# Expert retrieval: gate products moved from columns to a spread tile, activations taken in groups of four

## The chip, the core and the metric

The kernel runs on one NeuronCore of a Trainium2 chip. The metric is the device time of one execution in microseconds. Five engines have queues of their own and meet only through semaphores: PE (TensorE, matmul), DVE (VectorE), ACT (ScalarE), POOL (GpSimd) and SP (SyncE, which only issues DMAs here). POOL issues the indirect DMAs, called gathers below. Everything is float32.

## The reference

Two layers of a decoder: gated DeltaNet, then latent attention, and behind each the same channel mixer, PEER, in which every token picks 128 experts out of 16,384. There are 512 prompt tokens and 8 sample tokens. The change lies in the mixer alone:

```python
q = (x2 @ w_q).reshape(T, PEER_HEADS, 2, PEER_HALF)                # 8 heads, two halves of 128
s = jnp.einsum('thpd,hpnd->thpn', q, sub_keys)
sv, si = lax.top_k(s, PEER_TOPK)                                   # 16 of 128, for each half
cand = (sv[:, :, 0, :, None] + sv[:, :, 1, None, :])               # 16 x 16 sums
top_s, top_i = lax.top_k(cand, PEER_TOPK)                          # 16 of 256
idx = take_along_axis(cidx, top_i)
gate = jax.nn.softmax(top_s, axis=-1)
...
h = jnp.einsum('td,ted->te', xb, u_tab[ib])                        # a dot product per token and expert
act = jax.nn.gelu(h, approximate=False) * gb
return jnp.einsum('te,ted->td', act, v_tab[ib])
```

## The kernel before

The program is written phase by phase: `load`, the first mixer, `peer` for layer 0, the second mixer, `peer` for layer 1, `store`. Each phase is a block in which every engine has its own instruction stream, written out by hand; the order in the code is the order on the engine, and each `after(engine, ...)` is a wait on a semaphore count.

In `peer` the work is cut into 32 **units**: 8 heads (h) times 4 tiles of 128 tokens (t = 0..3), unit u = 4h + t. A unit has 16 **candidates** (c = 0..15): the c-th chosen expert of each of the 128 tokens. For a candidate
- POOL gathers 128 rows of 8 KB (both tables side by side, `uv`) into slot c mod 8 of `ring` (L1011);
- DVE multiplies the first half of each row with the token's row and sums it: the dot product, one column of `hs` (L1140);
- ACT applies Gelu to that column (`hg`, L1059), multiplies it by the gate (`hgg`, L1061) and scales the identity by it into a 128x128 diagonal (`diag`, L1065);
- PE multiplies the diagonal with the second half of the rows and accumulates in `po` (L1274), two matmuls of 512 columns, which the trace shows as four records.

POOL refills a slot when PE has finished with it (the `pv` count, L1010). Between the dots DVE does the top-k of the next unit in two halves (after candidates 3 and 7), adds the last unit's result to `x` and finishes the next unit's gates (after 11), and does the sample tokens' top-k, once per head in two halves: after candidate 13 of t=0 and of t=1. PE makes the next head's queries in pieces between the candidates of t=1 and t=2; ACT copies them out of PSUM at t=2, after candidates 1 and 13 (L1028). ACT takes the exponentials for the next unit's gates after candidate 8 (L1033). The first and last head are written out, the six between run in a loop (`turns`). SP reloads the query weights.

Of the kernel before, what the change touches and what calls it, by code (L numbers as in the profile page):

```python
# [30 lines left out]
P = 128  # L31
# [77 lines left out]
class Marks:  # L109
# [11 lines left out]
    def at(self, name, i, k):  # L121
        return self.sems[name], i * self.per[name] + k
# [701 lines left out]
WEIGH_C = 8  # L824
# [88 lines left out]
def peer(core, layer, oT, os, w_out):  # L913
# [5 lines left out]
    HALF = D // 2  # L919
    UNITS = NT * H  # L920
    T = NT + 1
    weight, keys, uv = (core.i[f"{n}{layer}"] for n in ("w_peer", "keys", "uv"))
    with Marks(core, "peer", o_w0=16, o_w1=16, gain=16, o_made=2, o_added=2, square=1, mean=1, root=1, inverse=1, row=1, turned=2, copied=1, copied2=1,
               inp=48, w0=16, w1=16, q_first=2, first_out=2, q_made=2, q_out=4, scored=1, top=TOP_STEPS, exped=1, gate=2,
               dot=TOPK, gelu=TOPK, factor=TOPK, diag=TOPK, pv=TOPK, added=1, sscored=1, stop=TOP_STEPS, sexped=1, sgate=2, flip=1,
# [16 lines left out]
        gate = [core.sbuf(ctx, "gate", [P, TOPK]) for _ in range(2)]  # L942
        hs = [core.sbuf(ctx, "hs", [P, TOPK]) for _ in range(2)]
        hg = [core.sbuf(ctx, "hg", [P, TOPK]) for _ in range(2)]
        hgg = [core.sbuf(ctx, "hgg", [P, TOPK]) for _ in range(2)]
        diag = core.sbuf(ctx, "diag", [P, RING, P])
        junk, gain = (core.sbuf(ctx, name, [P, D])[:, :] for name in ("junk", "gain"))
# [34 lines left out]
        with nc.Block() as block:  # L982
# [39 lines left out]
            def _(act):  # L1022
# [31 lines left out]
                def head(h, first, last):  # L1054
                    for t in range(NT):
                        u, a = NT * h + t, t % 2
                        for c in range(TOPK):
                            after(act, at("dot", u, c + 1))
                            act.activation(hg[a][:, c:c + 1], hs[a][:, c:c + 1], ACT.Gelu).then_inc(s["gelu"], 1)  # L1059
                            after(act, at("gelu", u, c + 1), at("gate", u, 2))  # L1060
                            act.activation(hgg[a][:, c:c + 1], hg[a][:, c:c + 1], ACT.Copy, scale=gate[a][:, c:c + 1]).then_inc(s["factor"], 1)  # L1061
                            after(act, at("factor", u, c + 1))
                            if c >= RING or t or not first:
                                after(act, at("pv", u, c - RING + 1))
                            act.activation(diag[:, c % RING, :], core.ident, ACT.Copy, scale=hgg[a][:, c:c + 1]).then_inc(s["diag"], 1)  # L1065
                            if c == WEIGH_C and not (last and t == NT - 1):
                                weigh(u + 1)
                            if c == WEIGH_C and t == 2:
                                after(act, at("stop", h, TOP_LOW), at("sgate", h, 0))
                                act.activation(ks.e[:, :], ks.tv[:, :], ACT.Exp, bias=ks.low[:, 0:1], accum_out=ks.z[:, 0:1]).then_inc(s["sexped"], 1)  # L1070
                            if c == 1 and t == 2 and not last:
                                queries(h + 1, 0)
                            if c == 13 and t == 2 and not last:
                                queries(h + 1, 1)
# [1137 lines left out]
```

## Time and profile before

| | |
|---|---|
| median of 3 executions | 4147.17 us (4146.17 to 4148.73) |
| the profiled execution | 4148.73 us, its span 4147.0 us |
| busy share of the span | PE 85%, DVE 62%, ACT 36%, POOL 33% |
| gathers in the two retrieval layers | 1024 |

Read the table from the bottom: an engine's busy share is a mean over phases that have different limits. The page's row of DMA by slices tells the phases apart, and the timeline tells within a phase who waits for whom. Times in rows are microseconds from the start of the span.

### The profile page before, as it was taken

What the parts mean: (1) busy time and instruction counts of PE and PEld (TensorE: products, weight loads), DVE (VectorE), ACT (ScalarE), POOL (GpSimd) and SP (SyncE); (2) the same over time, 40 slices, a digit from 0 to 9 for tenths busy, and PEclk for the clock granted to TensorE, in tenths of its full rate; (3) what the DMA queues carried; (4) which work ended last, traced back from release to release, by engine and by line L of the source; (5) the groups of instructions that cost most, each with busy time, mean ns of one, the idle gap of its engine ahead of it and who ended that gap; (6) DMA issues with size and microseconds to landing.
All of it is one profiled execution on the core that took longest, in us unless ns stands there. A gap on an engine that the chain in (4) does not pass through costs nothing. (4 is left out here: it accounts for less than half of the span.)

```text
span 4147.0 us, 47996 instructions
## 1 busy us (share of the span) xinstructions
PE 3517.3 (85%) x13207; PEld 1887.4 (46%) x13207; DVE 2579.0 (62%) x6388; ACT 1476.8 (36%) x4177; POOL 1350.2 (33%) x1196
## 2 busy tenths in 40 slices
PE   7997888888888797888878789898888897888887
PEld 6877784433333343333333467544333343333332
DVE  3665443677677777777734434337777777676774
ACT  2451211344343434444412332224344444443442
POOL 0014320344434444444400011015444344444442
PEclk9997889999999998999879889999999999999998
DMA  2220002899999999999931025439999999999997
GB/s 93 71 79 13 12 12 110 329 416 401 413 401 403 410 403 409 407 403 416 410 130 59 11 116 208 159 112 417 419 408 408 407 412 404 412 405 403 410 420 325
DMA packets 195538, 1208.32 MB, mean 291 GB/s; under 512 B 28744, under 2 KB 40272, under 8 KB 58720
## 3 DMA queue, kind: packets, MB, share of 16 engines
q0 software_dynamic: 153600, 1133.58, 67.0%
q1 hardware_dynamic: 41696, 72.24, 5.1%
q8 instruction: 63, 1.03, 0.1%
q14 instruction: 179, 1.47, 0.1%
HBM read 1197.88 MB, written 7.86 MB: 291 GB/s over the span
## 5 line engine op out<-in xcount | busy, mean ns | idle before, releaser
L1274 PE MATMUL po<-ring,diag 128*128 128x512 f32 x4096 | 1998.0, 635 | 406.0 <-ACT diag L1065 403.1
L1011 POOL DMA_INDIRECT ring<-in_uv,idx x1024 | 1167.3, 1140 | 1756.4 <-PE po L1274 1354.5
L1140 DVE SCALAR_TENSOR_TENSOR ring<-ring,xn 128x1024 f32<-128x1024 f32 x1024 | 1226.2, 1223 | 587.3 <-DMA ring<-in_uv,idx 531.5
L1274 PEld LDWEIGHTS po<-ring,diag 128*128 128x128 f32 x4096 | 780.8, 200 | 1446.8 <-issue 767.8
L1059 ACT ACTIVATE hg<-hs 128x1 f32<-128x1 f32 x1024 | 203.5, 199 | 1352.3 <-DVE ring L1140 1346.8
L1065 ACT ACTIVATE diag<-const,hgg 128x128 f32<-128x128 f32 x1024 | 411.4, 402 | 66.0 <-issue 4.6
L1061 ACT ACTIVATE hgg<-hg,gate 128x1 f32<-128x1 f32 x1024 | 302.0, 295 | 37.0
L1195 PE MATMUL wide<-xnT,w 128*128 128x512 f32 (+1 forms) x512 | 266.4, 606 | 2.1 <-ACT q L1029 1.5
L292 PE MATMUL acc<-xnT,w 128*128 128x260 f32 x1024 | 230.2, 386 | 0.7 <-ACT inp L413 0.7
L292 PEld LDWEIGHTS acc<-xnT,w 128*128 128x128 f32 x1024 | 196.1, 192 | 38.0 <-issue 7.2
L1196 PEld LDWEIGHTS wide<-xnT,w 128*128 128x128 f32 x512 | 99.5, 194 | 118.6 <-issue 111.9
L1223 PE MATMUL po<-ring,oT 128*128 128x512 f32 x256 | 116.7, 617 | 20.3 <-DMA ring<-in_w_gdn_out 11.0
L1195 PEld LDWEIGHTS wide<-xnT,w 128*128 128x128 f32 x512 | 92.8, 196 | 83.7 <-issue 83.7
L555 POOL TENSOR_TENSOR gU<-const,cols 128x512 f32<-128x512 f32 x8 | 8.4, 1045 | 332.8 <-POOLq L130 294.3
L1606 POOL COPY knh<-kn 128x512 f32 x8 | 4.9, 612 | 317.1 <-POOLq L130 225.9
L764 DVE TENSOR_TENSOR U<-pB,U 128x256 f32<-128x256 f32 x48 | 20.4, 425 | 126.4 <-PE pB L620 126.4
L2033 DVE COPY cT<-b 128x512 f32<-128x512 f32 x64 | 44.2, 690 | 71.6 <-PE b L1855 71.0
L1812 ACT ACTIVATE cT<-b 128x512 f32<-128x512 f32 x64 | 38.1, 595 | 141.2 <-PE b L1855 141.2
L1223 PEld LDWEIGHTS po<-ring,oT 128*128 128x128 f32 x256 | 50.2, 198 | 82.5 <-issue 61.9
L1140 DVE DVE_READ_ACCUMULATOR ring<-ring,xn 128x1 f32 x1024 | 83.6, 82 | 0.0
L1059 ACT ACT_TABLE_LOAD x64 | 82.1, 1283 | 1.1
L1033 ACT ACT_TABLE_LOAD x64 | 82.1, 1283 | 1.1
(466 smaller groups left out, 3956.5 us busy)
## 6 DMA issues: line engine op xcount, KB each, us to landing
w<-in_w_gdn SPq DMA_DIRECT2D x32, 512.0 KB, 3.5
w<-in_w_peer SPq DMA_DIRECT2D x32, 512.0 KB, 7.9
ring<-in_uv,idx POOLq DMA_INDIRECT x1024
out_ssm_s<-states SPq DMA_DIRECT2D x4, 1024.0 KB
ring<-in_w_gdn_out SPq DMA_DIRECT2D x4, 1024.0 KB, 10.5
ring<-in_w_mla_out SPq DMA_DIRECT2D x4, 1024.0 KB, 10.9
wq<-in_w_uq SPq DMA_DIRECT2D x1, 3072.0 KB, 14.1
x<-in_x_prompt SPq DMA_DIRECT2D x1, 2048.0 KB
```

Source lines behind the costliest of these rows:

```text
L292: last = pe.matmul(acc[c % 2][:, r, :], w[:, c, k, :], xnT[:, k, PART * r:PART * r + PART], start=k == 0, stop=k == KD - 1)
L1011: pool.indirect_dma_start(out=ring[:, c % RING, :], out_offset=None, in_=uv, in_offset=bass.IndirectOffsetOnAxis(ap=idx[t % 2][:, c:c + 1] ...
L1033: act.activation(k.e[:, :], k.tv[:, :], ACT.Exp, bias=k.low[:, 0:1], accum_out=k.z[:, 0:1]).then_inc(s["exped"], 1)
L1059: act.activation(hg[a][:, c:c + 1], hs[a][:, c:c + 1], ACT.Gelu).then_inc(s["gelu"], 1)
L1061: act.activation(hgg[a][:, c:c + 1], hg[a][:, c:c + 1], ACT.Copy, scale=gate[a][:, c:c + 1]).then_inc(s["factor"], 1)
L1065: act.activation(diag[:, c % RING, :], core.ident, ACT.Copy, scale=hgg[a][:, c:c + 1]).then_inc(s["diag"], 1)
L1140: dve.scalar_tensor_tensor(ring[:, c % RING, 0:D], ring[:, c % RING, 0:D], 1.0, xn[:, t, :], ALU.mult, ALU.mult, accum_out=hs[a][:, c:c + ...
L1195: pe.matmul(pq[:, start:], w[:, p, j, :], xnT[:, j, start:SEQ], start=j == 0, stop=j == KD - 1)
L1196: last = pe.matmul(pqs[:, :], w[:, p, j, :], xnT[:, j, SEQ:ROWS], start=j == 0, stop=j == KD - 1)
L1223: last = pe.matmul(po[t % 2][:n, HALF * e:HALF * e + HALF], rows, wo[:, k, HALF * e:HALF * e + HALF], start=k == 0, stop=k == KD - 1)
L1274: last = pe.matmul(po[a][:, HALF * e:HALF * e + HALF], diag[:, c % RING, :], ring[:, c % RING, D + HALF * e:D + HALF * e + HALF], start=c ...
L2033: dve.tensor_copy(cT[g % 2][:, 1, :, :], b1[g % 2][:, :, :]).then_inc(s["half1"], 1)
```

## The change

ACT no longer multiplies Gelu's result by the gate. Instead DVE writes, once per unit, a tile `gated` of 16 diagonal matrices: the identity, broadcast 16 times, times the gate, broadcast along each row (128 x 2048 elements, two such tiles in turn). A candidate's diagonal is then that diagonal matrix scaled by Gelu's result. ACT works in groups of four candidates: it waits for the fourth dot, applies Gelu to four columns at once and writes four diagonals. The exponentials move from behind candidate 8 to behind the second group (candidate 7), the copies of the queries at t=2 to the unit's start and end. The tile `gate` is single now, `hgg` is gone, and two scratch tiles of the prologue lie inside the second `gated` tile. Order and waits of PE and POOL are unchanged.

```diff
-WEIGH_C = 8
+GRP_C = 4
+WEIGH_G = 1
...
+        gated = [core.sbuf(ctx, "gated", [P, TOPK, P]) for _ in range(2)]
...
-        junk, gain = (core.sbuf(ctx, name, [P, D])[:, :] for name in ("junk", "gain"))
+        junk, gain = (gated[1][:, KD * j:KD * j + KD, :].rearrange("p c n -> p (c n)") for j in range(2))
...
-                        for c in range(TOPK):
-                            after(act, at("dot", u, c + 1))
-                            act.activation(hg[a][:, c:c + 1], hs[a][:, c:c + 1], ACT.Gelu).then_inc(s["gelu"], 1)
-                            after(act, at("gelu", u, c + 1), at("gate", u, 2))
-                            act.activation(hgg[a][:, c:c + 1], hg[a][:, c:c + 1], ACT.Copy, scale=gate[a][:, c:c + 1]).then_inc(s["factor"], 1)
-                            after(act, at("factor", u, c + 1))
-                            if c >= RING or t or not first:
-                                after(act, at("pv", u, c - RING + 1))
-                            act.activation(diag[:, c % RING, :], core.ident, ACT.Copy, scale=hgg[a][:, c:c + 1]).then_inc(s["diag"], 1)
-                            if c == WEIGH_C and not (last and t == NT - 1):
+                        if t == 2 and not last:
+                            queries(h + 1, 0)
+                        for g in range(GRPS):
+                            after(act, at("dot", u, GRP_C * (g + 1)))
+                            act.activation(hg[a][:, GRP_C * g:GRP_C * g + GRP_C], hs[a][:, GRP_C * g:GRP_C * g + GRP_C], ACT.Gelu).then_inc(s["gelu"], 1)
+                            after(act, at("gelu", u, g + 1), at("spread", u, 1))
+                            for c in range(GRP_C * g, GRP_C * g + GRP_C):
+                                if c == RING or c == 0:
+                                    after(act, at("pv", u, c - RING + GRP_C) if c or t or not first else (s["pv"], 0))
+                                act.activation(diag[:, c % RING, :], gated[a][:, c, :], ACT.Copy, scale=hg[a][:, c:c + 1]).then_inc(s["diag"], 1)
+                            if g == WEIGH_G and not (last and t == NT - 1):
                                 weigh(u + 1)
-                            if c == WEIGH_C and t == 2:
+                            if g == WEIGH_G and t == 2:
...
-                            if c == 1 and t == 2 and not last:
-                                queries(h + 1, 0)
-                            if c == 13 and t == 2 and not last:
-                                queries(h + 1, 1)
+                        if t == 2 and not last:
+                            queries(h + 1, 1)
...
-                    dve.tensor_scalar(gate[b][:, :], k.e[:, :], k.z[:, 1:2], None, ALU.mult).then_inc(s["gate"], 1)
+                    dve.tensor_scalar(gate[:, :], k.e[:, :], k.z[:, 1:2], None, ALU.mult).then_inc(s["gate"], 1)
+                    after(dve, at("gate", v, 2))
+                    dve.tensor_tensor(gated[b][:, :, :], core.const[:, C_ID:C_ID + 1, :].to_broadcast([P, TOPK, P]),
+                                      gate[:, :].rearrange("p (c o) -> p c o", o=1).to_broadcast([P, TOPK, P]), ALU.mult).then_inc(s["spread"], 1)
```

What stands on ACT in a row at the start of a unit with t=2, before (L1059 Gelu, L1061 gate product, L1065 diagonal, L1028 and L1029 the copies of the queries for prompt and sample tokens):

```order
L1059 ACTIVATE hg<-hs 128x1
L1061 ACTIVATE hgg<-hg,gate 128x1
L1065 ACTIVATE diag<-const,hgg 128x128
L1059 ACTIVATE hg<-hs 128x1
L1061 ACTIVATE hgg<-hg,gate 128x1
L1065 ACTIVATE diag<-const,hgg 128x128
L1028 ACTIVATE q<-wide 128x512
L1029 ACTIVATE q<-wide 128x8
L1059 ACTIVATE hg<-hs 128x1
L1061 ACTIVATE hgg<-hg,gate 128x1
L1065 ACTIVATE diag<-const,hgg 128x128
```

The same place in the changed kernel, whose lines are L1063 (Gelu), L1068 (diagonal), L1030 and L1031 (copies); the first two rows are the last group of t=1:

```order
L1063 ACTIVATE hg<-hs 128x4
L1068 ACTIVATE diag<-gated,hg 128x128 x4
L1030 ACTIVATE q<-wide 128x512
L1031 ACTIVATE q<-wide 128x8
L1063 ACTIVATE hg<-hs 128x4
L1068 ACTIVATE diag<-gated,hg 128x128 x4
```

Three instructions per candidate have become five per four candidates, and the copies stand ahead of the unit's first Gelu.

On DVE, in a unit with t=1, the changed kernel has this behind the dot of candidate 11 (L1136 adds the last unit's result, L1086 and L1088 make the gates, L1090 is the spread product, L1144 the dots, and the rows from L893 on are the sample tokens' second half):

```order
L1136 TENSOR_TENSOR x<-po,x 128x1024
L1086 RECIPROCAL z<-z 128x1
L1088 TENSOR_SCALAR gate<-e,z 128x16
L1090 TENSOR_TENSOR gated<-const,gate 128x2048
L1144 SCALAR_TENSOR_TENSOR ring,hs<-ring,xn 128x1024 x2
L893 CAST sif<-si 8x32
L894 TENSOR_TENSOR cand<-sv 8x256
```

Only the L1090 row is new on DVE; the other rows stood in this order before.

## Rows read from the trace of the kernel before

**Rows 1.** The page: busy shares; by 40 slices the DMA tenths and GB/s.
```profile
PE 3517.3 (85%) x13207; PEld 1887.4 (46%) x13207; DVE 2579.0 (62%) x6388; ACT 1476.8 (36%) x4177; POOL 1350.2 (33%) x1196
...
DMA  2220002899999999999931025439999999999997
GB/s 93 71 79 13 12 12 110 329 416 401 413 401 403 410 403 409 407 403 416 410 130 59 11 116 208 159 112 417 419 408 408 407 412 404 412 405 403 410 420 325
```

**Rows 2.** Windows, POOL's L1011: stretch, busy (count), PE clock, DMA share, GB/s.
```profile
3000.00:3500.00 500.00, 215.85 (x192) 0.94 1.00 408
```

**Rows 3.** Timeline (start, us, instruction, idle before): a candidate alone; PE to POOL.
```profile
4087.44 1.23 DVE L1140 SCALAR_TENSOR_TENSOR ring<-ring,xn 128x1024 f32<-128x1024 f32 x1 [1.26 <-DMA ring<-in_uv,idx]
...
4088.71 0.20 ACT L1059 ACTIVATE hg<-hs 128x1 f32<-128x1 f32 x1 [1.53 <-DVE ring L1140]
4088.94 0.29 ACT L1061 ACTIVATE hgg<-hg,gate 128x1 f32<-128x1 f32 x1
4089.27 0.40 ACT L1065 ACTIVATE diag<-const,hgg 128x128 f32<-128x128 f32 x1
4089.73 1.98 PE L1274 MATMUL po<-ring,diag 128*128 128x512 f32 x4 [0.51 <-ACT diag L1065]
...
1528.89 1.98 PE L1274 MATMUL po<-ring,diag 128*128 128x512 f32 x4 [2.20 <-ACT diag L1065]
...
1531.65 0.94 POOL L1011 DMA_INDIRECT ring<-in_uv,idx  x1 [4.22 <-PE po L1274]
```

**Rows 4.** Timeline: first refill after an empty stretch, fourth and fifth landing.
```profile
760.66 1.16 POOL L1011 DMA_INDIRECT ring<-in_uv,idx  x1 [24.07 <-PE po L1274]
...
774.98 1.22 DVE L1140 SCALAR_TENSOR_TENSOR ring<-ring,xn 128x1024 f32<-128x1024 f32 x1 [1.21 <-DMA ring<-in_uv,idx]
...
777.47 1.23 DVE L1140 SCALAR_TENSOR_TENSOR ring<-ring,xn 128x1024 f32<-128x1024 f32 x1 [0.91 <-DMA ring<-in_uv,idx]
```

**Rows 5.** Timeline of DVE, unit t=1: dot 7, both bursts' starts, dots 14 and 15.
```profile
1476.17 1.23 DVE L1140 SCALAR_TENSOR_TENSOR ring<-ring,xn 128x1024 f32<-128x1024 f32 x1 [2.21 <-DMA ring<-in_uv,idx]
...
1477.33 0.18 DVE L892 CAST sif<-si 128x32 f32<-128x32 uint32 x1
...
1492.26 0.17 DVE L892 CAST sif<-si 8x32 f32<-8x32 uint32 x1
...
1499.07 1.20 DVE L1140 SCALAR_TENSOR_TENSOR ring<-ring,xn 128x1024 f32<-128x1024 f32 x1
...
1500.21 1.21 DVE L1140 SCALAR_TENSOR_TENSOR ring<-ring,xn 128x1024 f32<-128x1024 f32 x1
```

**Rows 6.** Timeline of DVE: start of a first top-k half, and the dot behind it.
```profile
1425.33 0.49 DVE L871 MAX8 sv<-pS 128x8 f32<-128x128 f32 x2
...
1428.49 1.23 DVE L1140 SCALAR_TENSOR_TENSOR ring<-ring,xn 128x1024 f32<-128x1024 f32 x1
```

**Rows 7.** Groups of DVE by form: line, shapes, count, busy us, mean ns.
```profile
L1132 DVE TENSOR_TENSOR x<-po,x 128x1024 f32<-128x1024 f32 x64 | 78.1, 1220 | 4.2 <-PE po L1274 4.2
...
L893 DVE TENSOR_TENSOR cand<-sv 128x256 f32<-128x256 f32 x64 | 26.9, 420 | 0.0
```

**Rows 8.** Timeline of PE: 28 records without a pause; one candidate after idling.
```profile
1406.27 12.28 PE L1274 MATMUL po<-ring,diag 128*128 128x512 f32 x28 [0.32 <-ACT diag L1065]
...
1486.20 3.78 PE L1274 MATMUL po<-ring,diag 128*128 128x512 f32 x4 [3.69 <-ACT diag L1065]
```

**Rows 9.** Windows, PE: stretch, busy (count), granted clock, DMA share, GB/s.
```profile
1486.00:1488.00 2.00, 1.80 (x2) 0.50 0.98 410
```

**Rows 10.** Timeline of ACT at t=2: the first query copy and its wait.
```profile
1507.69 0.60 ACT L1028 ACTIVATE q<-wide 128x512 f32<-128x512 f32 x1 [2.89 <-PE pS L1210]
```

**Rows 11.** Timeline of the last unit: the last dot, PE's last candidates.
```profile
4102.34 1.22 DVE L1140 SCALAR_TENSOR_TENSOR ring<-ring,xn 128x1024 f32<-128x1024 f32 x1 [1.24 <-DMA ring<-in_uv,idx]
4103.11 8.36 PE L1274 MATMUL po<-ring,diag 128*128 128x512 f32 x12
```

**Rows 12.** Timeline of DVE in the prologue of layer 0.
```profile
731.66 0.68 DVE L1099 TENSOR_TENSOR xs<-po,xs 8x512 f32<-8x512 f32 x1 [6.19 <-PE po L1223]
```

More of the change, by code:

```diff
@@ L919, in peer @@
     HALF = D // 2
+    GRPS = TOPK // GRP_C
     UNITS = NT * H
@@ L923, in peer @@
     with Marks(core, "peer", o_w0=16, o_w1=16, gain=16, o_made=2, o_added=2, square=1, mean=1, root=1, inverse=1, row=1, turned=2, copied=1, copied2=1,
-               inp=48, w0=16, w1=16, q_first=2, first_out=2, q_made=2, q_out=4, scored=1, top=TOP_STEPS, exped=1, gate=2,
-               dot=TOPK, gelu=TOPK, factor=TOPK, diag=TOPK, pv=TOPK, added=1, sscored=1, stop=TOP_STEPS, sexped=1, sgate=2, flip=1,
+               inp=48, w0=16, w1=16, q_first=2, first_out=2, q_made=2, q_out=4, scored=1, top=TOP_STEPS, exped=1, gate=2, spread=1,
+               dot=TOPK, gelu=GRPS, diag=TOPK, pv=TOPK, added=1, sscored=1, stop=TOP_STEPS, sexped=1, sgate=2, flip=1,
                flipped=2, rowed=1, sdot=1, sgelu=1, szero=1, sact=2, spv=1, smoved=2, sadded=1,
@@ L941, in peer @@
         idx = [core.sbuf(ctx, "idx", [P, TOPK], U32) for _ in range(2)]
-        gate = [core.sbuf(ctx, "gate", [P, TOPK]) for _ in range(2)]
+        gate = core.sbuf(ctx, "gate", [P, TOPK])
+        gated = [core.sbuf(ctx, "gated", [P, TOPK, P]) for _ in range(2)]
         hs = [core.sbuf(ctx, "hs", [P, TOPK]) for _ in range(2)]
         hg = [core.sbuf(ctx, "hg", [P, TOPK]) for _ in range(2)]
-        hgg = [core.sbuf(ctx, "hgg", [P, TOPK]) for _ in range(2)]
         diag = core.sbuf(ctx, "diag", [P, RING, P])
-        junk, gain = (core.sbuf(ctx, name, [P, D])[:, :] for name in ("junk", "gain"))
+        junk, gain = (gated[1][:, KD * j:KD * j + KD, :].rearrange("p c n -> p (c n)") for j in range(2))
         ks = TopK(core, ctx, NS)
```

## The prediction

> **What bounds the kernel now.** I read the page first. PE is busy for 85% of the span and DVE for 62%, but the DMA row stands at 9 (90% or more) in all full slices of the two expert-retrieval layers, and nowhere else [rows 1]. The window view gives the rate: in 500 us of such a stretch POOL issues 192 gathers, 2.60 us each, and the 16 DMA engines are 1.00 busy at 408 GB/s [rows 2]. A gather brings 128 rows of 8 KB. So these layers run at the pace of the gathers, 1024 of them in all. For each, DVE's dot product (1.23 us) and PE's four matmul records (1.98 us) fit inside those 2.60 us [rows 3]. What can cost time is therefore one thing: the DMA engines running dry. They do when POOL, which may refill a ring slot only after PE has finished with it, refills too late.
>
> To see how late is too late, two numbers are needed.
> - **Service time of a slot**, from landing to refill. In the last unit nothing disturbs it: the dot starts at 4087.44, Gelu at 4088.71, the product with the gate at 4088.94, the diagonal at 4089.27, PE at 4089.73 for 1.98 us, so 4.27 us to the end of PE [rows 3]. In the loop POOL issues 0.78 us after PE's end (1528.89 + 1.98 to 1531.65, the last two rows there). Together 5.05 us.
> - **Fixed time of a gather** beside its transfer. At 760.66 POOL refills the first slot after DMA had run dry; the fourth gather of that run is waited for by a dot at 774.98, and the next one lands 2.49 us later [rows 4]. 14.32 us less four transfers is 4.36 us at 2.49 each, or 3.92 at 2.60. I take 4.1.
>
> Today each of the 8 slots goes back alone: 5.05 + 4.1 = 9.2 us against the 7 other transfers (18 us), a margin of some 9 us. It swallows every top-k burst on DVE, and the trace shows no loss from them.
>
> **The change part by part.**
>
> *The batch of four (ACT).* Gelu now waits for four dots, then four diagonals follow. ACT loses the 1024 products with the gate and three Gelus out of four. ACT is 36% busy, so this alone brings no time; it takes the 0.33 us step from Gelu to diagonal (4088.94 to 4089.27 [rows 3]) out of the service time, which becomes 4.72 us. But a slot is now held until the last of its group has landed and been dotted. At that moment only the other four slots, 4 x 2.60 = 10.4 us of transfers, keep DMA busy. The margin falls from 9 us to 10.4 - 4.72 - 4.1 = **1.6 us**. In an undisturbed group it is still positive: PE gives back the four slots 1.73 us apart (28 records in 12.28 us [rows 8]), faster than the 2.60 at which they are used. So plain groups cost nothing.
>
> *The spread product (DVE).* Each unit gets one tensor_tensor of 128x2048 after dot 11. The trace has no such width; 128x1024 takes 1220 ns and 128x256 takes 420 [rows 7], so 1.04 ns per element, 2.29 us alone and about 2.2 between neighbours. Bounds: 1.2 (as the half as wide one) to 2.5. For the very first unit of a layer it falls into the prologue, where DVE idles 6.19 us for PE [rows 12]: nothing.
>
> *Which groups are late.* DVE's work between two dots decides. Take the second unit of a head (t=1), which has both its own top-k half after dot 7 and the sample group's half after dot 13. In the trace dot 7 (1476.17) still waits for its landing; the first burst begins at 1477.33, the second at 1492.26, and dot 15 runs from 1500.21 to 1501.4 with its accumulator: 24.0 us from dot 7 to dot 15, without a pause [rows 5]. Eight gathers land in 20.8 us. With the 2.2 us of the spread it is 26.2: dot 15 is **5.4 us late**. Before, being late held back only the slots not yet dotted. Now slots 12 and 13, dotted before the sample's 6.81 us (1492.26 to 1499.07), wait for 14 and 15 as well, and the whole group comes back late. PE, which sits idle meanwhile, restarts slowly: after 3.69 us without work a candidate took 3.78 us instead of 1.98 [rows 8], at a granted clock of 0.50, the 1.2 GHz level [rows 9]. That adds 1.8 us to the first slot. DMA runs dry for 5.4 + 1.8 - 1.6 = 5.6 us, once per head, 8 heads in 2 layers: 16 x 5.6 = **90 us**. Bounds: 3.8 each (61 us) if PE stays at the full clock, 6.6 (106 us) if the second candidate is slow too.
>
> *The first unit of a head (t=0)* has the shorter sample half, 3.16 us by the row of the full-width one [rows 6], instead of 6.81: 22.6 us of DVE work, 1.8 late. Less the margin that is 0.2 us, with a slow restart 2.0. I take 0.9: 16 x 0.9 = **14 us** (3 to 32). The units t=2 and t=3 have no such burst: 26.2 - 6.8 = 19.4 us in 20.8, never late.
>
> *The query copies (ACT).* At t=2 the copy of the next head's first half now stands ahead of all of the unit's work, not behind candidate 1; the second stands at the end, not behind candidate 13. ACT already waited 2.89 us there for PE's score [rows 10], queued behind the last group of t=1. That group is the late one, so this wait grows, and behind it in ACT's queue stand Gelu and the diagonals of the first group of t=2, for which PE and POOL wait. It hits only what the 5.6 us of dry DMA have not already excused: between 0 and 2.8 us (the latter if half of the group goes at the low clock), I take 1.0, for 7 heads in 2 layers: **14 us** (0 to 39). The late second copy lies beside PE's last four candidates and costs nothing.
>
> *The end of a layer.* The last dot starts at 4102.34, and PE is through at 4111.47 [rows 11], as it was behind by three candidates. Now four candidates and the two sample rows that stand between them start only after that dot: 4103.6 + 0.7 + 6.9 + 3.6 = 4114.8, 3.3 us later: **7 us** for both layers (0 to 14).
>
> Moved or renamed buffers (the gain and the scratch rows inside the second spread tile) are used in the prologue only. Loads of ACT's tables stay as many. The sum is 90 + 14 + 14 + 7 = **125 us**. The profiled execution took 4148.73 us around its span of 4147.0; the median is 1.6 lower. So 4147.2 + 125 = **4272 us**. With all terms at their lower ends 68 us (4215), at their upper ends 191 us (4338).
>
> By a row the fixed time is 4.1 us. The Trainium skill (DMA: Bandwidth & Descriptors, Anatomy of one DMA) puts setup and completion of such a gather at about 2.0 us. By its figure the margin would be 3.7 us and the sum, as an estimate, 3.5 x 16 + 7 = 63 us. The trace with its 4.36 or 3.92 does not bear it out for these gathers.
>
> **The rivals.**
> - *The batch is hidden (no change, 4147).* The margin is really above 7 us, because something before the transfers queues more than I see. For it: DMA never drops below 9. Against it: the count of slots is plain, and 24.0 us of DVE work against 20.8 is in the rows before anything is added. Chance 0.07.
> - *Only the late dots cost (4215).* PE stays at the full clock and no copy matters: 3.8 x 16 + 3 + 4 = 68 us. Chance 0.17.
> - *The clock falls in every group (about 4400).* PE now works 6.9 us and idles 3.5 us per group. If each of these idle stretches is followed by a slow first candidate, every group's margin of 1.6 us is gone (1.8 us), and the second candidate adds up to 0.8. Over the 224 groups that are not priced above at 0.2 to 1.0 us this is 45 to 224 us more; in the middle 4272 + 130. For it: a gap of 3.69 us did it once [rows 8]. Against: PE also has queries and scores to fill the gaps. Beside it stands the Trainium skill (TensorE: Matmul & The Clock Gate, HAM oscillation), which says that bursts parted by waits for DMA start cold each time; by that rule this rival would be the forecast. Chance 0.09.
> - *Faster (about 4085).* The stretches at 408 GB/s are 2.4% below the 418 and more that single slices of the page reach [rows 1], 63 us in all. If that is lost where ACT's chain of three small instructions and PE's interleaving leave slots unserved, then fewer ACT instructions and undivided bursts of PE win it. It decides if DMA is short of requests now. Against it: DMA is 1.00 busy in that same window [rows 2], so the missing rate is not idle time. Chance 0.07.
>
> **How the numbers follow.** Forecast 0.60, late dots alone 0.17, clock 0.09: slower 0.86. Hidden 0.07: same. Faster 0.07. Within 0.2% (8 us) a measurement of this kernel can't tell from no change. The range goes from 4185, somewhat below the lower ends, to 4370, which takes in the lower half of the clock rival (from 4147 + 125 + 45). Left out are the hidden case, the faster one and the rest of the clock rival, 0.19 together.
>
> **What would show it.** In the profile after: the DMA row loses its even 9s, its share in the retrieval windows falls from 1.00 to about 0.95; POOL still issues 192 x 2.60/2.72, some 183 gathers per 500 us; PE's longest waits are for diagonals behind the dots at t=1; the DVE rows show one 128x2048 product of about 2.3 us per unit. If the DMA share stays at 1.00, the margin was wrong. If it falls evenly in all four units, the clock is the cause and not the late dots. If the spread takes much less than 2.2 us, 5.4 shrinks with it.

## The result, and the profile after

The changed kernel takes **4363.81 us** (median of 4 runs, 4358.91 to 4370.08) against 4146.67 us of the kernel before: a ratio of 1.053, 95% interval 1.0506 to 1.0554, 217 us slower. The forecast was 4272 us (+125). The direction was right, the time is near the upper end of the range (4370), and the forecast size is a little over half of the measured one. The profiled execution took 4357.57 us, 209 more than that of before.

The page of the kernel after, the rows that answer to [rows 1], and from its groups the new product and PE's candidates (count | busy us, mean ns | idle before, by what it was ended):

```profile
PE 3574.1 (82%) x13207; PEld 1935.9 (44%) x13207; DVE 2725.2 (63%) x6452; ACT 964.7 (22%) x2385; POOL 1407.0 (32%) x1196
...
DMA  2220013999999999999921034269999999999997
GB/s 94 69 70 12 13 60 129 384 384 374 368 391 377 382 377 360 401 363 406 380 72 56 10 160 198 102 256 381 375 394 376 377 376 374 394 370 383 369 386 290
...
L1278 PE MATMUL po<-ring,diag 128*128 128x512 f32 x4096 | 2049.4, 655 | 561.5 <-ACT diag L1068 558.3
...
L1090 DVE TENSOR_TENSOR gated<-const,gate 128x2048 f32<-128x2048 f32 x64 | 146.7, 2292 | 2.2
```

The tenths of the DMA row still say 9 all through the two retrieval layers. The rate under it says more: some 380 GB/s where there were some 408. ACT fell from 36% to 22% busy, and nothing came of it. The window view of POOL's gathers, which answers to [rows 2] (stretch, busy (count), PE clock, DMA share, GB/s):

```profile
3000.00:3500.00 500.00, 217.62 (x180) 0.91 0.96 382
1000.00:1500.00 500.00, 212.25 (x178) 0.91 0.95 377
```

180 gathers where there were 192, at a DMA share of 0.96: this is where the time went. POOL issues its gathers with holes between them now.

One such hole, at the end of a unit t=1, in the timeline (start, us, instruction, idle before). L1144 is the dot, L1063 Gelu, L1278 PE's candidates, L1013 POOL's refill, L872 DVE's first step of the top-k:

```profile
1367.16 1.21 DVE L1144 SCALAR_TENSOR_TENSOR ring<-ring,xn 128x1024 f32<-128x1024 f32 x1
...
1368.42 0.20 ACT L1063 ACTIVATE hg<-hs 128x4 f32<-128x4 f32 x1 [13.47 <-DVE ring L1144]
1368.65 1.28 ACT L1068 ACTIVATE diag<-gated,hg 128x128 f32<-128x128 f32 x4
1369.11 8.58 PE L1278 MATMUL po<-ring,diag 128*128 128x512 f32 x16 [4.10 <-ACT diag L1068]
1373.32 0.94 POOL L1013 DMA_INDIRECT ring<-in_uv,idx  x1 [8.41 <-PE po L1278]
...
1380.34 0.60 ACT L1030 ACTIVATE q<-wide 128x512 f32<-128x512 f32 x1 [10.40 <-PE pS L1214]
1380.39 0.50 DVE L872 MAX8 sv<-pS 128x8 f32<-128x128 f32 x2 [5.67 <-issue]
```

and the same stretch in the window view of PE (stretch, busy (count), granted clock, DMA share, GB/s):

```profile
1368.00:1370.00 2.00, 0.89 (x1) 0.66 1.01 426
1370.00:1372.00 2.00, 2.00 (x4) 0.50 0.55 225
1372.00:1374.00 2.00, 2.00 (x6) 0.98 0.04 16
1374.00:1376.00 2.00, 2.00 (x6) 1.00 0.53 106
```

The reader is to see the chain that the prediction described. Dot 15 starts at 1367.16. PE has idled 4.10 us, starts at a granted clock of 0.50 (the 1.2 GHz level), and gives back the first slot so late that POOL refills at 1373.32. By then the DMA engines are dry: shares of 0.55, 0.04 and 0.53.

What the prediction did not describe stands 15 us earlier, in the third group of the same unit (candidates 8 to 11), behind the second half of the unit's own top-k. Its timeline:

```profile
1352.16 1.22 DVE L1144 SCALAR_TENSOR_TENSOR ring<-ring,xn 128x1024 f32<-128x1024 f32 x1
...
1353.43 0.21 ACT L1063 ACTIVATE hg<-hs 128x4 f32<-128x4 f32 x1 [4.78 <-DVE ring L1144]
...
1354.12 8.83 PE L1278 MATMUL po<-ring,diag 128*128 128x512 f32 x16 [1.98 <-ACT diag L1068]
...
1357.84 1.30 POOL L1013 DMA_INDIRECT ring<-in_uv,idx  x1 [4.79 <-PE po L1278]
```

and its windows of PE:

```profile
1356.00:1358.00 2.00, 2.00 (x4) 0.50 1.00 418
1358.00:1360.00 2.00, 2.00 (x5) 0.90 0.82 262
1360.00:1362.00 2.00, 2.00 (x6) 1.00 0.79 270
```

Here PE idled only 1.98 us, yet worked at a clock of 0.50 from 1356 to 1358, and the DMA share fell to 0.82 and 0.79 after it. The hole is small, but every unit has a third group.

**All holes together.** From the landings of all 768 gathers of heads 1 to 6 in both layers I took the spacing of each gather from the one ahead, less the 2.49 us of an undisturbed one, and summed it by the group whose slots are being refilled. In us per head (the first and last head are taken to be like the rest):

| slots of | before | after | difference | x 16 heads |
|---|---|---|---|---|
| last group (c 12 to 15), t=1 | 1.9 | 6.5 | 4.6 | 74 |
| last group, t=0 | 0.4 | 1.1 | 0.7 | 11 |
| last groups, t=2 and t=3 | 1.0 | 0.5 | -0.5 | -8 |
| third groups (c 8 to 11) | 4.4 | 7.5 | 3.1 | 50 |
| first and second groups | -0.2 | 3.9 | 4.1 | 66 |
| a head | 7.5 | 19.5 | 12.0 | 193 |

The head's period measured from dot to dot says the same: 167.3 us before, 179.4 after. The rest lies in the two ends of a layer (below). So the late dots cost nearly what had been forecast for them, and more than half of the loss is in groups that had been priced at nothing. A single row moves by up to 0.7 us per head with how a landing is read from the trace, the period does not. And a wider spacing is not always dry DMA: before, at a share of 1.00, about 2.4 of the 7.5 us stand in spacings in which the query weights are reloaded.

### The profile page after: what moved, and what is told of

Its sections match the earlier page's. It is cut to its first block and busy times, and to the rows that moved or that the text cites. A ratio compares the mean times of both kernels' runs of the same rounds, so it can differ in the third digit from the quotient of the medians.

```text
span 4355.8 us, 44204 instructions
## 1 busy us (share of the span) xinstructions
PE 3574.1 (82%) x13207; PEld 1935.9 (44%) x13207; DVE 2725.2 (63%) x6452; ACT 964.7 (22%) x2385; POOL 1407.0 (32%) x1196
## 3 DMA queue, kind: packets, MB, share of 16 engines
q8 instruction: 63, 1.03, 0.1%
## 5 line engine op out<-in xcount | busy, mean ns | idle before, releaser
L1278 PE MATMUL po<-ring,diag 128*128 128x512 f32 x4096 | 2049.4, 655 | 561.5 <-ACT diag L1068 558.3
L1013 POOL DMA_INDIRECT ring<-in_uv,idx x1024 | 1224.9, 1196 | 1904.1 <-PE po L1278 1496.4
L1144 DVE SCALAR_TENSOR_TENSOR ring<-ring,xn 128x1024 f32<-128x1024 f32 x1024 | 1223.5, 1223 | 527.0 <-DMA ring<-in_uv,idx 479.6
L1278 PEld LDWEIGHTS po<-ring,diag 128*128 128x128 f32 x4096 | 826.8, 209 | 1611.3 <-issue 971.7
L1063 ACT ACTIVATE hg<-hs 128x4 f32<-128x4 f32 x256 | 52.6, 205 | 1986.8 <-DVE ring L1144 1986.8
L1068 ACT ACTIVATE diag<-gated,hg 128x128 f32<-128x128 f32 x1024 | 327.1, 390 | 16.0 <-ACT hg L1063 9.1
L1090 DVE TENSOR_TENSOR gated<-const,gate 128x2048 f32<-128x2048 f32 x64 | 146.7, 2292 | 2.2
L872 DVE MAX8 sv<-pS 128x8 f32<-128x128 f32 x128 | 31.6, 289 | 146.8 <-issue 93.1
L1136 DVE TENSOR_TENSOR x<-po,x 128x1024 f32<-128x1024 f32 x64 | 78.1, 1220 | 13.9 <-PE po L1278 13.9
L1144 DVE DVE_READ_ACCUMULATOR ring<-ring,xn 128x1 f32 x1024 | 83.4, 81 | 0.0
```

The costliest lines, as they stand in the source:

```text
L1013: pool.indirect_dma_start(out=ring[:, c % RING, :], out_offset=None, in_=uv, in_offset=bass.IndirectOffsetOnAxis(ap=idx[t % 2][:, c:c + 1] ...
L1063: act.activation(hg[a][:, GRP_C * g:GRP_C * g + GRP_C], hs[a][:, GRP_C * g:GRP_C * g + GRP_C], ACT.Gelu).then_inc(s["gelu"], 1)
L1068: act.activation(diag[:, c % RING, :], gated[a][:, c, :], ACT.Copy, scale=hg[a][:, c:c + 1]).then_inc(s["diag"], 1)
L1090: dve.tensor_tensor(gated[b][:, :, :], core.const[:, C_ID:C_ID + 1, :].to_broadcast([P, TOPK, P]), gate[:, :].rearrange("p (c o) -> p c o" ...
L1136: dve.tensor_tensor(core.x[:, t, :], po[t % 2][:, :], core.x[:, t, :], ALU.add).then_inc(s["added"], 1)
L1144: dve.scalar_tensor_tensor(ring[:, c % RING, 0:D], ring[:, c % RING, 0:D], 1.0, xn[:, t, :], ALU.mult, ALU.mult, accum_out=hs[a][:, c:c + ...
```

## The experiments

Each was timed in rounds against the kernel before on the same chip; times are medians. The differences are made to the kernel after, except in the last one. None leaves work out.

**1. One at a time, with the spread product kept.**

```diff
-GRP_C = 4
-WEIGH_G = 1
+GRP_C = 1
+WEIGH_G = 8
```
Not shown above: the wait for `pv` is per candidate again, and the query copies stand behind candidates 1 and 13. Those two moves come along with the smaller group; the copies alone are experiment 8.

> The spread tile stays, the groups go: Gelu and diagonal per candidate as before, and the query copies and the exponentials at their old places. Theory (slots held by the group): the margin is back at some 9 us, so the 217 us vanish: 4135 to 4165 us, DMA share 1.00. Rival (the 2.3 us product on DVE, 147 us busy in all, is what costs): at least half of the loss stays, 4250 us or more.

4153.57 us, before 4148.15: ratio 1.0013 (1.0003 to 1.0022). Window view of its gathers:

```profile
3000.00:3500.00 500.00, 238.30 (x191) 0.93 1.00 407
```

The DMA share is 1.00 again. The last dot of t=1 is 6.4 us late in this kernel, later than in the one after (5.7), and nothing is lost by it. The 2.29 us on DVE cost nothing by themselves; it takes the batch to make a late dot count.

**2. The batch without the spread product.** ACT makes four products with the gate per group instead.

```diff
-                            after(act, at("gelu", u, g + 1), at("spread", u, 1))
+                            after(act, at("gelu", u, g + 1), at("gate", u, 2))
+                            for c in range(GRP_C * g, GRP_C * g + GRP_C):
+                                last_f = act.activation(hgg[a][:, c:c + 1], hg[a][:, c:c + 1], ACT.Copy, scale=gate[a][:, c:c + 1])
+                            last_f.then_inc(s["factor"], 1)
+                            after(act, at("factor", u, g + 1))
...
-                                act.activation(diag[:, c % RING, :], gated[a][:, c, :], ACT.Copy, scale=hg[a][:, c:c + 1]).then_inc(s["diag"], 1)
+                                act.activation(diag[:, c % RING, :], core.ident, ACT.Copy, scale=hgg[a][:, c:c + 1]).then_inc(s["diag"], 1)
...
-                    dve.tensor_tensor(gated[b][:, :, :], core.const[:, C_ID:C_ID + 1, :].to_broadcast([P, TOPK, P]),
-                                      gate[:, :].rearrange("p (c o) -> p c o", o=1).to_broadcast([P, TOPK, P]), ALU.mult).then_inc(s["spread"], 1)
```

> The groups of four stay, the spread tile goes: ACT multiplies by the gate again, four small products per group, and diagonals come from the identity. Theory (slots held): most of the loss stays; DVE is relieved of 2.2 us per unit, which takes up to 2.2 us out of the late last group at t=0 and t=1 and puts 1.3 us on ACT in front of PE in every group: 4280 to 4350 us. Rival (the spread product): 4140 to 4180 us.

4443.98 us, ratio 1.0705 (1.0669 to 1.0741): 80 us slower than the kernel after, where 14 to 84 us less had been expected. Timeline of ACT, one group of it:

```profile
3218.32 0.21 ACT L1063 ACTIVATE hg<-hs 128x4 f32<-128x4 f32 x1 [5.79 <-DVE ring L1145]
3218.55 0.85 ACT L1066 ACTIVATE hgg<-hg,gate 128x1 f32<-128x1 f32 x4
3219.44 1.28 ACT L1072 ACTIVATE diag<-const,hgg 128x128 f32<-128x128 f32 x4
```

From Gelu to the first diagonal it is 1.12 us here, 0.23 in the kernel after (1368.42 to 1368.65). These 0.9 us stand ahead of PE in each of the 256 groups. Were there 1.6 us of margin left in every group, they would have been free. By the sum over landings the refills behind first groups alone lose 9.8 us per head instead of 2.0. The second groups, with the same 0.9 us added, lose no more than they did (some 0.7 us per head, 2.2 in the kernel after). What tells the two apart is PE: its first candidate takes 3.5 us on average in the first groups and 2.0 in the second ones. So a group that PE meets at full clock still has these 0.9 us to give, and one that begins with a slow candidate has not. Experiment 5 has the same picture.

**3. Pairs instead of fours.**

```diff
-GRP_C = 4
-WEIGH_G = 1
+GRP_C = 2
+WEIGH_G = 3
...
-                                if c == RING or c == 0:
-                                    after(act, at("pv", u, c - RING + GRP_C) if c or t or not first else (s["pv"], 0))
+                                if c % GRP_C == 0 and (c >= RING or t or not first):
+                                    after(act, at("pv", u, c - RING + GRP_C))
```

> Groups of two instead of four. Theory: six other slots cover a pair, 15 us less 9.1 is a margin of 5.9 us instead of 0.9 to 1.6, and the sample tokens' burst falls between two pairs; only rare cases exceed it: 4147 to 4175 us. Rival (a cost per unit that does not depend on the size of the group, as the moved copies or the spread product): above 4220 us.

4192.91 us, ratio 1.0107 (1.009 to 1.0124). Six other slots cover a held pair, and most of the loss is gone; 45 us stay, where 0 to 28 had been expected. By the sum over landings a head loses 3.1 us more than before (its period is 170.4 us), and all of it lies in gathers that land for t=2: there ACT's query copy still stands ahead of the unit's first pair, and PE's query pieces stand between the candidates. Which of the two it is was not tested.

**4. The sample tokens' two halves behind dot 15 instead of 13.**

```diff
-                            if c == 13 and t == 0:
+                            if c == 15 and t == 0:
...
-                            if c == 13 and t == 1:
+                            if c == 15 and t == 1:
```

> The changed kernel with the sample tokens' top-k halves behind dot 15 instead of dot 13, so that they hold back no group that is half dotted. Theory of the prediction (90 + 14 us from the last groups of t=1 and t=0): 4364 - 104 + 16 x 1 (the burst now delays a first group by about 1 us) = 4275 us. Rival (the second group of every unit, behind the top-k's second half, is the larger part): at most 60 us are won, 4300 to 4340 us.

4282.89 us, ratio 1.0319 (1.0291 to 1.0348): 81 us less than after, as expected. This undoes the lateness of the last groups at t=0 and t=1, and 81 is near the 85 us (74 + 11) of the first two rows of the table. The nearness is in part luck: in the sum over landings the refills of t=1's last group go from 6.5 to 1.2 us per head, but those of the first groups, ahead of which the halves now stand, lose some 2 us more.

**5 and 6. One half of the unit in groups, the other one at a time.**

```diff
+PARTS = [(0, 4), (4, 8)] + [(c, c + 1) for c in range(8, 16)]
```
and in the other kernel (in both the loop over groups goes through `PARTS`, and each group waits for its own `pv` count)
```diff
+PARTS = [(c, c + 1) for c in range(8)] + [(8, 12), (12, 16)]
```

> Candidates 0 to 7 in two groups of four, 8 to 15 one by one (Gelu and diagonal each); all else as in the changed kernel. Theory (a group costs where a burst of DVE falls into it or just before it: behind dot 7, and behind dot 13): groups 0 and 1 have at most the 3.2 us half before them and are nearly free, 4150 to 4190 us. Rival (any group of four is short of margin): half of the loss stays, 4230 to 4280 us.

> The mirror: candidates 0 to 7 one by one, 8 to 15 in two groups of four. Theory: most of the loss is here, 4290 to 4350 us. Rival (any group): 4230 to 4280 us.

First half grouped: 4211.49 us, before 4144.27, ratio 1.016 (1.014 to 1.0179), 67 us, more than expected. Second half grouped: 4341.2 us, ratio 1.045 (1.0415 to 1.0484), 197 us, as expected. The first number speaks plainly: in these groups no sample half stands between the dots, their last dots (c 3 and 7) are on time, and they still cost 67 us. "Plain groups cost nothing" does not hold as a whole. Where the 67 us lie the timeline of the first kernel shows, in the first and second group of a unit t=1 (L1145 is the dot here, L1279 PE's candidates):

```profile
1307.52 1.22 DVE L1145 SCALAR_TENSOR_TENSOR ring<-ring,xn 128x1024 f32<-128x1024 f32 x1 [1.24 <-DMA ring<-in_uv,idx]
...
1309.62 9.35 PE L1279 MATMUL po<-ring,diag 128*128 128x512 f32 x16 [5.44 <-ACT diag L1069]
...
1320.89 7.11 PE L1279 MATMUL po<-ring,diag 128*128 128x512 f32 x16
```

and the window view of PE in the first of them:

```profile
1310.00:1312.00 2.00, 2.00 (x3) 0.50 1.01 422
```

The fourth dot is on time, it waits for its landing. PE has idled 5.44 us, starts at a granted clock of 0.50, and the group takes 9.35 us. The second group follows on PE's query work and takes 7.11. I sorted the first and second groups of t=0, 1 and 3 (the same 12 heads, 72 groups, every fourth dot within 0.2 us of its landing) by the time that PE's first candidate takes, 1.98 us at full clock, and took what the refills of the group lose by the landings:

| kernel | first candidate up to 2.8 us | over 2.8 us |
|---|---|---|
| after | 45 groups, 0.04 us each | 27 groups, 1.16 us each |
| first half grouped | 37 groups, 0.14 us each | 35 groups, 1.23 us each |
| experiment 2 | 37 groups, 0.18 us each | 35 groups, 2.12 us each |

So a plain group that PE meets at full clock does cost nothing, and one that begins with a slow candidate costs about 1.2 us. This is read from the traces; no run put the clock up ahead of the first groups.

The two halves add up to 264 us, more than the 217 of both together, so the shares overlap. The landings show one reason: the first groups lose some 5 us per head with the first half grouped, and 2.0 in the kernel after, where at t=1 and t=2 PE comes from a late last group and meets them at full clock.

**7. The clock kept up.** Into PE's idle stretches ahead of the groups go matmuls of a zero matrix that add nothing to `po` (1536 of them; nothing is left out).

```diff
+FILL = [{3: 3, 7: 8, 11: 6}, {7: 4, 11: 8}, {11: 4}, {3: 3, 7: 8, 11: 4}]
...
+                            for _ in range(FILL[t].get(c, 0)):
+                                pe.matmul(po[a][:, 0:2 * P], nought[:, :], core.const[:, 0:2, :].rearrange("p a n -> p (a n)"), start=False, stop=False)
```
Not shown above: the zero matrix `nought` and the wait for it. No filling stands ahead of the first group of a unit.

> The changed kernel plus matmuls of 256 columns with a zero matrix on PE behind candidates 3, 7 and 11, 3 to 8 of them, where PE would idle until the next group; they add zeros. They keep TensorE's clock from falling. Theory (the slow first candidate after an idle stretch, 1.8 us, is part of the price of the second and the last group): granted clock above 0.95 in the retrieval stages, 4364 - 60 = 4300 us, between 4260 and 4330. Rival (the clock is a bystander): 4350 to 4400 us, or slower by what the added matmuls delay.

4298.61 us, ratio 1.0373 (1.0351 to 1.0396): 65 us less than after, for more work. Its window view (busy and count of PE, weight loads, DVE, ACT, POOL; clock, DMA share, GB/s):

```profile
1000.00:1500.00 500.00, 448.19 (x1237) 228.32 (x1236) 373.25 (x919) 105.02 (x292) 212.95 (x182) 0.97 0.97 387
```

and the same third group of t=1 in its timeline:

```profile
1342.91 7.13 PE L1281 MATMUL po<-ring,diag 128*128 128x512 f32 x16 [0.25 <-ACT diag L1070]
```

The granted clock rises from 0.91 to 0.97 and the third group takes 7.13 us where it took 8.83. The last group of t=1 was not reached by the filling in this head: the window view of PE has it still at the lower level, with the DMA dry beside it.

```profile
1358.00:1360.00 2.00, 2.00 (x3) 0.57 0.28 107
1360.00:1362.00 2.00, 2.00 (x4) 0.58 0.00 0
```

Over 12 heads the first candidate of that group takes more than 2.8 us in 5 (in all 12 without the filling). By the sum over landings 30 to 40 us come from the third groups and some 18 from the last group of t=1; so most was won in other groups than the one for which the prediction had charged the slow start.

**8. The query copies back behind candidates 1 and 13.**

```diff
-                        if t == 2 and not last:
-                            queries(h + 1, 0)
...
+                            if g == 0 and t == 2 and not last:
+                                queries(h + 1, 0)
+                            if g == 3 and t == 2 and not last:
+                                queries(h + 1, 1)
```
With groups of four these places are behind group 0 and behind group 3.

> The changed kernel with the two query copies of t=2 behind the first and the last group instead of ahead of the first and behind all. Theory of the prediction (14 us, 0 to 39): 4350 us, from 4325 to 4364. Rival (the copy is what makes the 4.4 us gap at t=2, for ACT waited 131 us in all for PE's scores there): 4290 us or less.

4361.77 us, ratio 1.0531 (1.0499 to 1.0562), beside 1.053 for the kernel after: no difference. The copy's place costs nothing that these runs can show.

**9. The spread product made twice.**

```diff
+                    dve.tensor_tensor(gated[b][:, :, :], core.const[:, C_ID:C_ID + 1, :].to_broadcast([P, TOPK, P]),
+                                      gate[:, :].rearrange("p (c o) -> p c o", o=1).to_broadcast([P, TOPK, P]), ALU.mult).then_inc(s["spread"], 1)
+                    after(dve, at("spread", v, 1))
```
ACT waits for the second of the two.

> The changed kernel with the spread product made twice in a row, 2.3 us more of DVE per unit at the same place. Theory (time of DVE behind dot 11 goes one to one into the last group of t=0 and t=1, and in t=2 and t=3 it begins to count as 19.4 + 2.3 exceeds the 19.9 us of eight landings): 16 x 4.6 + 32 x 1 = some 100 us more, 4465 us (4430 to 4500). Rival (the late last group is excused by what comes behind it, DVE's time hardly counts): below 4400 us.

4445.89 us, before 4144.84, ratio 1.072 (1.0702 to 1.0737): 82 us for 2.29 us more per unit, as expected. The last dot of t=1 is 7.4 us late instead of 5.7, that of t=0 4.0 instead of 1.9. On DVE the same instruction is free one candidate at a time (experiment 1) and costs 82 us for its 147 us of busy time (64 x 2.29) once the slots are held in fours.

**10. Both: experiments 4 and 7 in one kernel.** Its edit is the two edits together.

> Both remedies at once on the changed kernel: the sample tokens' halves behind dot 15, and the added zero matmuls that keep PE's clock up. Theory (the two shares, 81 and 65 us, are of different groups and mostly add): 4364 - 81 - 50 = 4230 us (4210 to 4250); what is left belongs to the second group behind the top-k's second half. Rival (they are one loss seen twice): 4280 us, no better than the better of them.

4257.63 us, ratio 1.0258 (1.0217 to 1.03): 106 us less than after, where the two alone took 81 and 65. They overlap by 40 us, and it came out 8 us above the expected range. 113 us stay with no sample half ahead of a last dot and the clock at 0.97. By the sum over landings some 52 of them stand behind first groups, ahead of which there is no filling (PE's first candidate is still over 2.8 us in 22 of 48), some 35 behind second groups, 29 of them at t=2, where PE's query pieces stretch the group to 10.4 us, and 13 behind last groups; the ends of the layers take 9 more than before.

**11. The kernel before, with the sample halves behind dot 15.** The only run that starts from the kernel before, with the edit of experiment 4.

> The kernel before, one candidate at a time, with the sample tokens' halves behind dot 15. Theory (a margin of 9 us excuses where the burst stands): same as before, 4140 to 4155 us. Rival (the burst cost something before too): 4125 us or less, which would beat both kernels.

4143.96 us, ratio 0.9994 (0.9982 to 1.0005): no difference. In that kernel there is nothing to win by it: its DMA share is 1.00. No version that I ran beats the kernel before.

**12. The score earlier.** The waits of DVE showed a line that the prediction did not have. Kernel after (total, times, longest us):

```profile
DVE sv L872 <- issue: 93.1, 17, 8.7
DVE sv L872 <- PE pS L1214: 53.7, 7, 14.4
```

DVE's top-k at t=2 waits for PE's score, in the stretch shown above for 5.67 us. To see whether it costs, PE's last piece of query work of t=1 was moved behind the score, on top of experiment 8:

```diff
+                        if t == 2 and not last_head:
+                            queries(h + 1, 0, 6, 8)
...
-                            if t == 1 and c % 4 == 3 and not last_head:
+                            if t == 1 and c % 4 == 3 and c < 15 and not last_head:
```

> The kernel after with the query copies back behind candidates 1 and 13 (as in the run in which the copies alone were put back, 4361.77 us), and besides with PE's last piece of query work of a t=1 unit moved behind the score, so that the score's product ends some 2.2 us earlier at the start of t=2. Theory: DVE's new wait for that score at t=2, 5.67 us in the stretch read, holds back the dots behind it and so costs what it lasts; 2.2 us less of it in 14 units is 31 us, so about 4332. Rival: at that moment the transfers are dry anyway and no landed slot waits for a dot, so the wait is filled with nothing that could be done: no change from the run with the copies put back, about 4362 (4350 to 4370).

4356.51 us, before 4149.48, ratio 1.0504 (1.0482 to 1.0526), beside 1.0531 (1.0499 to 1.0562) of experiment 8. Its waits:

```profile
DVE sv L872 <- issue: 64.5, 14, 6.2
```

The wait became 30 us shorter in the sum (94.3 in experiment 8). The time became 5 us shorter by the medians, 11 by the ratios, and perhaps not at all: the intervals overlap. The 31 us of the first theory are more than either, though not far outside what four runs a side allow. The second theory has the wait beside dry DMA engines, with no landed slot to serve. In the stretch above that holds for most of it: the next gather is that of the refill at 1373.32, it landed at 1379.0, and the wait ends at 1380.39. What excuses the rest is the group: its slots wait for the fourth dot, and that dot starts on time (0.08 us behind its landing, mean of 12 heads).

## Why the prediction was right or wrong, point by point

- **What bounds it, and the mechanism: right.** The DMA engines run dry because a slot is held for its group. Experiment 1 shows it from one side (no batch, share 1.00), the windows of the kernel after from the other. The marks named for it came out nearly as told: a share of 0.95 to 0.96 and 178 to 180 gathers per 500 us (183 were forecast). One did not: the row of DMA tenths kept its even 9s.
- **"So plain groups cost nothing", with a margin of 1.6 us and PE at full clock: the step that failed.** It had two faults. The margin was worked out with 2.60 us per transfer, the mean of a long window, and with 4.1 us for the fixed time, the mean of two readings that used different paces. While transfers run unhindered they take 2.49 us, as [rows 4] had it; four of them last 9.96 us, and with the same pace the fixed time is 4.36. That leaves 9.96 - 4.72 - 4.36 = 0.9 us. The landings of the kernel after bear it out: a group's first refill that came 4.0 to 4.5 us ahead of the last landing lost nothing (spacing 2.54 us, median of 11), one that came 3 to 4 us ahead did (3.77 us, median of 50). The second fault was larger: the slow first candidate, 1.8 us, was charged in the last groups of t=0 and t=1 alone. In the kernel after PE's first candidate took over 2.8 us in 65 of 192 groups, and 48 of them are other groups than those. 1.8 us are more than 0.9. In the third groups the fourth dot is also 0.5 to 1.1 us late on average, behind the longer half of the top-k. A third thing was left out: at t=2 PE gives the slots back 2.8 us apart and not 1.73, as query pieces stand between the candidates. Measured: 50 us behind third groups and 66 us behind first and second ones, 116 us that the sum had at zero. Experiment 5 shows that groups with all dots on time cost 67 us, and its table in which of them; experiment 7 takes out the part of the clock that the filling reaches.
- **The last group of t=1, 90 us: right in its mechanism.** 74 us by the landings. The dot was 5.7 us late on average (5.4 forecast), and PE's first candidate after it was slow. Two faults offset each other here: with the margin of 0.9 the term is 5.7 + 1.8 - 0.9 = 6.6 us per head, and 6.5 were measured, but 1.9 of them are in the kernel before too, where the prediction had seen no loss. Experiment 4 takes 81 us out for this term and the next.
- **The last group of t=0, 14 us: right in size.** 11 us by the landings; the dot was 1.9 us late (1.8 forecast), and PE's first candidate was slow in 5 of 12 heads.
- **t=2 and t=3 never late: right** for their last groups, which lost nothing.
- **The spread product, 2.29 us alone, and free in the prologue: right.** 2292 ns; experiment 1 shows it free without the batch, experiment 9 its price with it.
- **The query copies, 14 us: wrong, nothing.** Experiment 8 moved them back and got no time for it. The wait is long (10.40 us in the stretch above), but PE, which holds the score back, is the engine that the group behind it needs too, and its queue has the score ahead of the next candidates whatever the order on ACT. That reason is read from the code and not tested by itself.
- **DVE's wait for the score at t=2: missed, and it costs little.** It is in no term. Experiment 12 took 30 us out of it and got 5 to 11.
- **The end of a layer, 7 us for both: too small.** The timeline of the last unit, which answers to [rows 11]:

```profile
4302.53 1.23 DVE L1144 SCALAR_TENSOR_TENSOR ring<-ring,xn 128x1024 f32<-128x1024 f32 x1 [1.26 <-DMA ring<-in_uv,idx]
...
4304.49 3.48 PE L1278 MATMUL po<-ring,diag 128*128 128x512 f32 x4 [3.22 <-ACT diag L1068]
...
4312.04 8.25 PE L1278 MATMUL po<-ring,diag 128*128 128x512 f32 x12
```

  PE is through 17.8 us after the start of the last dot, before it was 9.1. That is 8.6 us for this layer; in the other it is 10.2 (from 7.5 to 17.7), 19 for both, against 3.3 and 7. The order of the work was right. The sizes were not: the first candidate took 3.48 us behind 3.22 us of idling, and the last three took 8.25 where 6.9 had been put for all four. The 8.25 could have been read: before, the last three took 8.36 [rows 11]. Three sevenths of 12.28, 5.3 us, would be full clock by [rows 8]. PE falls to the lower level there without a pause, behind the matmuls of the sample rows, in both kernels (windows of PE before and after):

```profile
4104.00:4106.00 2.00, 2.00 (x4) 0.50 1.03 430
...
4312.00:4314.00 2.00, 2.00 (x4) 0.50 0.76 311
```

- **The sum.** 74 + 11 - 8 + 50 + 66 + 19 = 212 us, against 209 between the two profiled executions. The forecast's 125 had 104 for the first two, 14 and 7 for copies and ends, and nothing for the 116. (Its lower ends, 61 + 3, add up to 64 us and not to 68.)
- **The clock rival (about 4400)** was the nearest to the time and was given 0.09. Its condition holds in part: PE falls to the lower level in groups that the forecast had at full speed, such as the one at 1354.12, 48 in 12 heads. Keeping the clock up behind candidates 3, 7 and 11 is worth 65 us (experiment 7), not the 130 of that rival, and with the clock at 0.97 and no late last dots 113 us still stay, some 52 of them in first groups that the filling does not reach. So the rival names a part of the cause, and by the landings a large part of what the forecast had left out. The page TensorE: Matmul & The Clock Gate (HAM oscillation) of the Trainium skill says that bursts parted by waits for DMA begin cold; the stretches at 0.50 and experiment 7 agree with it.
- **The short fixed time** of the page DMA: Bandwidth & Descriptors (Anatomy of one DMA) of the Trainium skill would have given, as an estimate, 63 us. The measured 217 do not decide about it, as they have other causes. The trace does: of the gathers that were refilled with the DMA engines dry, 12 in the kernel after, the median landed 5.6 us behind POOL's start, 3.1 us beside a transfer of 2.49. That is more than 2.0 and less than 4.36. The 4.36 us of [rows 4] hold more than one gather's fixed time: the first of that run landed 5.7 us after its refill, but the next two 2.89 and 3.22 us behind the one ahead of them. As the lead that a refill needs while others are under way, 4.36 is right by the landings (above).

**What stays open.** The division by groups in experiments 2, 5 and 10 is read from landings and PE's records; a run with filling ahead of the first groups, which would test it, was not made. Why a gather's spacing widens as it does when its refill comes late (3.77 us at a lead of 3 to 4) is not known, and with it the 80 us of experiment 2 can be placed but not derived. Why pairs (experiment 3) still cost 45 us at t=2 was not tested.

## What to carry to other kernels

When slots of a ring are given back in batches, the cover for a refill is (slots - batch) transfers, and it has to hold the whole way from the last landing to the next request plus the fixed time of the DMA; work this margin out with the pace of an undisturbed transfer, not with the mean of a long window, and hold a margin of about one us against everything that can strike a plain group: here one restart of PE at the lower clock, 1.8 us, was more than the 0.9. A cost of zero for "the plain case" deserves the same bounds as the large terms: here it stood for 224 groups, and half a us each came to 116 us, nearly the whole forecast of 125. Time taken from an engine that is 36% busy bought nothing here, while a us added to one at 62% was free as long as each slot went back alone, and cost more than half of its length when it did not.

## What the runs showed that I had not expected

- **The DMA share understates a loss.** From before to after it falls from 1.00 to 0.95 or 0.96, the rate from 408 to 382 and from 405 to 377 GB/s, 6 to 7%. Over the retrieval stretches 2.4% of the 8 KB packets took over 400 ns before and 4.6% after, and the mean went from 320 to 329 ns: packets that follow a dry stretch are longer, and the time counts as busy. In the kernel after, 8 KB packets that start behind 1 us with a share under 0.3 took 766 ns on average (399 packets), those behind a share over 0.95 took 323. Count gathers or GB/s.
- **Adding work made the kernel faster.** 1536 matmuls with zeros took 65 us off (experiment 7); PE's mean clock in the window rose from 0.91 to 0.97.
- **PE was at the lower clock after shorter idling than I had seen before.** After 1.98 us of idling at 1354.12 the group ran partly at 0.50, and at the end of a layer PE fell to it with no pause at all (windows above). The prediction took 3.69 us of idling [rows 8] as the example and charged the slow start only where gaps were as long.
